# Gate and up projections of an FFN in seven block products for eight on two of three token groups, with the next pair's first two operands ahead of a round's down product

### What does this kernel compute?

```python
D_MODEL = 1024; SEQ = 1024; DEC_SEQ = 64; D_FF = 2816; DEPTH = 2
def rmsnorm(x, g):
    y = x * lax.rsqrt(jnp.mean(x * x, axis=-1, keepdims=True) + RMS_EPS)
    return y * g
def swiglu(h, wg, wu, wd):
    return (jax.nn.silu(h @ wg) * (h @ wu)) @ wd
for i in range(DEPTH):
    ...                                   # mixers
    x = x + concat(mixer outputs) @ w_out
    h = rmsnorm(x, norm_ffn_g[i])
    x = x + swiglu(h, ffn_w_gate[i], ffn_w_up[i], ffn_w_down[i])
y = rmsnorm(x, norm_final_g)
```

### What was edited?

On token groups 0 and 1 (384 tokens each), gate and up of one pair are taken as one product of a 2 by 2 arrangement of weight blocks (gate and up, by the two halves of the 1,024 input features) with a 2 by 2 arrangement of token blocks (the two halves, by the two groups). It is computed in seven block products, each of four k steps, with four sums of weight blocks for every pair (S1 to S4, by DVE) and four sums of token blocks made once for each FFN. Group 2 keeps its four block products. The weights pass as half tiles ("operands") through four places; three buffers hold the loaded tiles. A down product now follows every two pairs and is added over two hidden tiles at a time; the first two operands (A11, A12) of the next pair come ahead of it, except in the last round. The FFN code is written out without loops. The layout of w_d in memory is changed to match. Bank numbers and event names below are those of the diff; parts left out are marked.

```diff
-HID = 6
-FFN_GROUPS = [(0, FT % HID)] + [(k, HID) for k in range(FT % HID, FT, HID)]
+KH = KT // 2
+HID = 2
+ROUNDS = FT // HID
+PAIR_OPS, DOWN_OPS = 8, 4
+ROUND_OPS = HID * PAIR_OPS + DOWN_OPS
+LAYER_OPS = ROUNDS * ROUND_OPS
+ROUND_TILES = 2 * HID + 2
+OP_END = (2, 4, 5, 6, 7, 8, 9, 11)
+A11, A12, S2, S3, S1, A21, S4, A22 = range(PAIR_OPS)
+P1, E1, P2, E2, P6, P7, P5, F1, P3, F2, P4 = range(1, 12)
+G0_SUM, G2_DONE, G0_DONE, U1_SUM, G1_DONE, U1_DONE, U2_DONE, U0_SUM, U0_DONE = range(1, 10)
+BANK_A, BANK_B, BANK_D, BANK_E, BANK_F = range(5)
+DOWN_BANKS = (5, 6, 7, BANK_B)
+DOWN_ORDER = (1, 2, 0)
 NPB = 14
 PBW = 1 + SEQ + 1 + DEC
...
+        t_hi = at("t_hi", [P, 3, KH, 384], BIG0 + KT * tok, F32R)
+        t_lo = at("t_lo", [P, 3, KH, 384], BIG0 + KT * tok + 18432, F32R)
...
+        raw = [w_raw[0], w_raw[1], at("w_raw2", [P, KT, P], zc0)]
...
+        op_order = []
+        for r in range(ROUNDS):
+            for p in range(HID * r, HID * (r + 1)):
+                op_order += [("pair", p, op) for op in range(0 if p % HID or p == 0 else S2, PAIR_OPS)]
+            if r < ROUNDS - 1:
+                op_order += [("pair", HID * (r + 1), A11), ("pair", HID * (r + 1), A12)]
+            op_order += [("down", r, u) for u in range(DOWN_OPS)]
+        op_place = {op: i for i, op in enumerate(op_order)}
...
+        def operand_parts(i):
+            s, half = i % 4 // 2, i % 2
+            return w_hi[s][:, KH * half:KH * (half + 1), :], w_lo[s][:, KH * half:KH * (half + 1), :]
+        BLOCK_LIST = ([("h", k, 0) for k in range(KT)] + [("h", k, 2) for k in range(KT)]
+                      + [("h", k, 1) for k in range(KH, KT)] + [("t4", k, 1) for k in range(KH)])
+        N_BLOCKS = len(BLOCK_LIST)
+        TOKEN_ORDER = (1, 2, 0)
+        def sp_ffn(sp, layer):
+            s = S_IN[layer] + 1
+            for t in range(ROUNDS * ROUND_TILES):
+                n, slot = raw_tile(layer, t)
+                r, j = divmod(t, ROUND_TILES)
+                if t < 2:
+                    sp.wait_ge(sm["w_lo_ready"], bases[s] + KT - 1 + t)
+                elif t >= 3:
+                    old_r, old = divmod(t - 3, ROUND_TILES)
+                    if old < 2 * HID:
+                        last = pair_op(layer, HID * old_r + old // 2, A22 if old % 2 else S4)
+                    else:
+                        last = down_op(layer, old_r, 2 * (old - 2 * HID) + 1)
+                    sp.wait_ge(sm["operand_lo"], last + 1)
+                if j < 2 * HID:
+                    src = d[f"w_gu{layer}"][2 * HID * r + j, :, :, :]
+                else:
+                    src = d[f"w_d{layer}"][r, j - 2 * HID, :, :, :]
+                sp.dma_start(raw[slot][:, :, :], src).then_inc(raw_loaded[slot], 16)
+        def pe_block(pe, bank, parts, hi, lo, cn, first, last):
+            w_h, w_l = parts
+            out = PS[:, bank, 0:cn]
+            for k in range(KH):
+                pe.matmul(out, w_h[:, k, :], hi[:, k, :], start=first and k == 0, stop=False, skip_group_check=True)
+                pe.matmul(out, w_h[:, k, :], lo[:, k, :], start=False, stop=False, skip_group_check=True)
+                ins = pe.matmul(out, w_l[:, k, :], hi[:, k, :], start=False, stop=last and k == KH - 1,
+                                skip_group_check=True)
+            ins.then_inc(sm["pair_product"], 1)
+        def pe_pair(pe, layer, p, part):
+            q = layer * FT + p
+            low, high = slice(0, KH), slice(KH, KT)
+            def evacuated(step):
+                if q:
+                    pe.wait_ge(sm["pair_evac"], 9 * (q - 1) + step)
+            def blocks_ready(n):
+                if p == 0:
+                    pe.wait_ge(sm["block_lo"], layer * N_BLOCKS + n)
+            def tokens_ready(n):
+                if p == 0:
+                    pe.wait_ge(sm["token_lo"], layer * 3 * KH + 3 * (KH - 1) + n)
+            def h_block(bank, parts, k, g, first=True, last=True):
+                pe_block(pe, bank, parts, h_hi[:, k, token_cols(g)], h_lo[:, k, token_cols(g)], GROUPS[g][1], first, last)
+            def t_block(bank, parts, j, first):
+                pe_block(pe, bank, parts, t_hi[:, j, :, :], t_lo[:, j, :, :], 384, first, True)
+            if part == 0:
+                parts = pe_operand(pe, pair_op(layer, p, A11))
+                if p == 0:
+                    pe.wait_ge(sm["evac_done"], bases[S_IN[layer] + 2] * NG - 1)
+                evacuated(G1_DONE)
+                blocks_ready(KH)
+                h_block(BANK_A, parts, low, 0)
+                if p == 0:
+                    pe.wait_ge(sm["evac_done"], bases[S_IN[layer] + 2] * NG)
+                evacuated(G2_DONE)
+                blocks_ready(KT + KH)
+                h_block(BANK_E, parts, low, 2, last=False)
+                parts = pe_operand(pe, pair_op(layer, p, A12))
+                evacuated(G0_SUM)
+                if p % HID and layer * ROUNDS + p // HID:
+                    pe.wait_ge(sm["down_added"], (layer * ROUNDS + p // HID) * KT * NG)
+                blocks_ready(KT)
+                h_block(BANK_B, parts, high, 0)
+                blocks_ready(2 * KT)
+                h_block(BANK_E, parts, high, 2, first=False)
+                if p == 0:
+                    pe_stats(pe, 1 + 2 * layer)
+                return
+            parts = pe_operand(pe, pair_op(layer, p, S2))
+            pe.wait_ge(sm["first_copy"], 3 * q + 1)
+            tokens_ready(1)
+            t_block(BANK_A, parts, 1, False)
+            parts = pe_operand(pe, pair_op(layer, p, S3))
+            evacuated(U0_SUM)
+            tokens_ready(2)
+            t_block(BANK_D, parts, 2, True)
+            parts = pe_operand(pe, pair_op(layer, p, S1))
+            pe.wait_ge(sm["first_copy"], 3 * q + 2)
+            tokens_ready(3)
+            t_block(BANK_A, parts, 0, False)
+            parts = pe_operand(pe, pair_op(layer, p, A21))
+            evacuated(U2_DONE)
+            h_block(BANK_F, parts, low, 2, last=False)
+            parts = pe_operand(pe, pair_op(layer, p, S4))
+            pe.wait_ge(sm["first_copy"], 3 * q + 3)
+            blocks_ready(2 * KT + KH)
+            h_block(BANK_A, parts, high, 1, first=False)
+            parts = pe_operand(pe, pair_op(layer, p, A22))
+            h_block(BANK_F, parts, high, 2, first=False)
+            pe.wait_ge(sm["pair_evac"], 9 * q + U1_SUM)
+            blocks_ready(N_BLOCKS)
+            h_block(BANK_D, parts, low, 1, first=False)
+        def pe_down(pe, layer, r):
+            n = layer * ROUNDS + r
+            q = layer * FT + HID * r + HID - 1
+            def products(v, g, kk, parts):
+                w_h, w_l = parts
+                m = v // NG % 2
+                out = PS[:, DOWN_BANKS[v % 4], 0:GROUPS[g][1]]
+                hi, lo = hidden_hi_part(kk, g), hidden_lo_part(kk, g)
+                if v < NG:
+                    pe.wait_ge(sm["hid_lo_ready"], NG * (q - 1 + kk) + DOWN_ORDER.index(g) + 1)
+                pe.matmul(out, w_h[:, HID * m + kk, :], hi, start=kk == 0, stop=False)
+                pe.matmul(out, w_h[:, HID * m + kk, :], lo, start=False, stop=False)
+                return pe.matmul(out, w_l[:, HID * m + kk, :], hi, start=False, stop=kk == HID - 1)
+            def bank_free(v):
+                if r == 0 and v == 0:
+                    pe.wait_ge(sm["stat_read"], (2 + 2 * layer) * NG)
+                if v == 3:
+                    pe.wait_ge(sm["pair_evac"], 9 * (q + (r < ROUNDS - 1)) + G0_SUM)
+                if v >= 4 or (n and v != 3):
+                    pe.wait_ge(sm["down_added"], n * KT * NG + v - 3)
+            for u in range(DOWN_OPS):
+                parts = pe_operand(pe, down_op(layer, r, u))
+                for m in range(2):
+                    events = [(6 * u + NG * m + e, g) for e, g in enumerate(DOWN_ORDER)]
+                    if u == 0 and m == 0:
+                        for v, g in events:
+                            bank_free(v)
+                            products(v, g, 0, parts)
+                        for v, g in events:
+                            products(v, g, 1, parts).then_inc(sm["down_product"], 1)
+                        continue
+                    for v, g in events:
+                        bank_free(v)
+                        products(v, g, 0, parts)
+                        products(v, g, 1, parts).then_inc(sm["down_product"], 1)
+        def pe_ffn(pe, layer):
+            pe_pair(pe, layer, 0, 0)
+            for p in range(FT):
+                pe_pair(pe, layer, p, 1)
+                if p + 1 < FT:
+                    pe_pair(pe, layer, p + 1, 0)
+                if p % HID == HID - 1:
+                    pe_down(pe, layer, p // HID)
+        def act_operand(act, i):
+            layer, n = divmod(i, LAYER_OPS)
+            kind, p, op = op_order[n]
+            if n < 4:
+                act.wait_ge(sm["product_done"], (bases[S_IN[layer] + 1] + KT - 1 + n // 2) * NG)
+        def act_first_copy(act, layer, p):
```

(258 more changed lines are left out.)

304 lines of the change are left out of this document (158 added, 146 removed).

### What does the profiler show before the change?

The page is one execution under the profiler, slowest core; times in us unless marked ns, Lnnn a source line. Parts: engine busy times, 40 slices in busy tenths (PEclk is TensorE's granted clock), DMA queues, the critical chain, the costliest instruction groups (busy, mean ns, idle before and its releaser), DMA issues.

```text
span 2944.8 us, 58317 instructions
## 1 busy us (share of the span) xinstructions
PE 2779.7 (94%) x24001; PEld 2636.9 (90%) x24001; DVE 1166.2 (40%) x2252; ACT 752.5 (26%) x1449; POOL 830.8 (28%) x628
## 2 busy tenths in 40 slices
PE   7998888888999999999999999898999999999997
PEld 6997766665999999999999999666999999999997
DVE  5127677754242221111114699954232121221223
ACT  4013334427131121121122210455231211211211
POOL 2121000001543232232237322222632332332345
PEclk9999999999999999999999999999999999999999
DMA  6594000000311111111111211202111111111112
GB/s 155 60 63 46 4 4 3 3 23 6 107 37 35 58 41 45 43 46 42 49 39 47 105 49 52 82 1 83 43 40 46 44 38 55 43 36 50 43 41 77
DMA packets 54147, 138.67 MB, mean 47 GB/s; under 512 B 7392, under 2 KB 23392, under 8 KB 53728
## 3 DMA queue, kind: packets, MB, share of 16 engines
q1 hardware_dynamic: 53984, 136.31, 18.4%
HBM read 119.71 MB, written 16.59 MB: 46 GB/s over the span
## 4 chain that ended last, share of the span: by engine, by line
PE 79%; issue 7%; DVE 6%; ACT 3%; SPq 1%; POOL 1%; DMA 1%; POOLq 0%; DVEq 0%; ACTq 0%
PE PS L331 22%; PE PS L333 22%; PE PS L332 22%; PE PS L1513 1%; PE PS L986 1%; PE PS L1095 1%; SPq L1850 1%; DVE h_lo L503 1%; POOL w_lo L459 1%; PE PS L1580 1%; PE PS L1554 1%; PE PS L1107 1%; DVE xx L1441 1%; DMA w_raw<-in_w_oe 1%; PE PS L1110 1%
## 5 line engine op out<-in xcount | busy, mean ns | idle before, releaser
L331 PE MATMUL PS<-h_hi,w_hi 128*128 128x384 f32 (+1 forms) x3456 | 1133.8, 328 | 37.5 <-DVE h_lo L503 26.1
L332 PE MATMUL PS<-h_lo,w_hi 128*128 128x384 f32 (+1 forms) x3456 | 1131.7, 327 | 0.0
L333 PE MATMUL PS<-h_hi,w_lo 128*128 128x384 f32 (+1 forms) x3456 | 1131.5, 327 | 0.0
L459 POOL TENSOR_TENSOR w_lo<-w_raw,w_hi 128x1024 fp32r<-128x1024 f32 (+2 forms) x208 | 474.6, 2282 | 1081.3 <-ACT w_hi L425 1081.3
L331 PEld LDWEIGHTS PS<-h_hi,w_hi 128*128 128x128 f32 x3456 | 651.7, 189 | 40.0 <-issue 38.2
L332 PEld LDWEIGHTS PS<-h_lo,w_hi 128*128 128x128 f32 x3456 | 651.6, 189 | 0.3
L333 PEld LDWEIGHTS PS<-h_hi,w_lo 128*128 128x128 f32 x3456 | 651.6, 189 | 0.0
L425 ACT ACTIVATE w_hi<-w_raw 128x1024 fp32r<-128x1024 f32 (+2 forms) x208 | 201.9, 971 | 892.3 <-PE PS L333 855.5
L333 PE MATMUL PS<-hid_hi,w_lo 128*128 128x384 f32 (+1 forms) x1056 | 346.9, 328 | 0.0
L331 PE MATMUL PS<-hid_hi,w_hi 128*128 128x384 f32 (+1 forms) x1056 | 346.7, 328 | 0.0
L332 PE MATMUL PS<-hid_lo,w_hi 128*128 128x384 f32 (+1 forms) x1056 | 346.6, 328 | 0.0
(11 more groups left out here) (256 smaller groups left out, 2595.3 us busy)
## 6 DMA issues: line engine op xcount, KB each, us to landing
w_raw<-in_w_gu SPq DMA_DIRECT2D x88, 512.0 KB, 3.5
w_raw<-in_w_d SPq DMA_DIRECT2D x48, 384.0 KB, 3.1
w_raw<-in_w_e SPq DMA_DIRECT2D x20, 512.0 KB, 6.2
w_raw<-in_w_o SPq DMA_DIRECT2D x20, 512.0 KB, 3.5
x<-in_x SPq DMA_DIRECT2D x4, 1536.0 KB, 9.5
x_home<-x SPq DMA_DIRECT2D x1, 4352.0 KB, 13.2
w_raw<-in_w_oe SPq DMA_DIRECT2D x8, 512.0 KB, 6.6
w_raw<-in_w_d SPq DMA_DIRECT2D x16, 256.0 KB, 2.7
```

Of the source, the lines that this page charges most:

```text
L331: pe.matmul(out, w_h, a_h, start=k == 0, stop=False)
L332: pe.matmul(out, w_h, a_l, start=False, stop=False)
L333: last = pe.matmul(out, w_l, a_h, start=False, stop=k == kn - 1)
L459: pool.tensor_tensor(w_lo[slot][:, 0:kn, :], w_raw[slot][:, 0:kn, :], w_hi[slot][:, 0:kn, :].bitcast(F32), ALU.subtract).then_inc(sm["w_lo ...
```

### How long did it take before?

| | |
|---|---|
| time, median of 3 runs | 2952.89 us (2948.58 to 2965.92) |
| the profiled execution: its time, its span | 2946.56 us, 2944.8 us |
| PE busy, share of the span | 2779.7 us, 94% |
| DVE, ACT, POOL busy | 1166.2, 752.5, 830.8 us (40%, 26%, 28%) |
| share of the chain that ended last: PE, issue, DVE, ACT | 79%, 7%, 6%, 3% |
| DMA queues, share of 16 engines' span | 18.4% and 0.3% |

### What was expected?

The prediction took the FFN to be bound by TensorE's matmul pace: 2953 - 91 saved + 11 new waits + 26 at the edges = 2899, taken as 2896 us, range 2866 to 2935.

### Faster or slower?

The edit saved 1.7% of the run time.

The kernel after takes 2907.7 us as a median (2907.37 to 2909.06, 4 runs); the kernel before took 2958.4 us beside it (2948.58 to 2965.92, 4 runs). The ratio is 0.9828, with a 95% interval of 0.9808 to 0.9847: 50.7 us less. The profiled execution took 2908.01 us with a span of 2906.2 us. The two traces differ by less, 38.6 us, because the traced execution of before (2946.56 us) was faster than all four of its timed runs; what follows accounts for these 38.6 us.

A forecast was written before the change was run, and what follows sets the result against it.

The forecast's parts named there:

- The main cause: FFN rounds: 12 matmuls of 384 tokens fewer per pair at 0.173 us, 22 pairs in two layers, saving 91 us.
- New waits in the rounds: FFN rounds: in-order engines and only four operand places allowed 0.5 us a round, 11 us over 22 rounds.
- The forecast loads: Per pair with its share of down: POOL some 15 us, DVE about 15, ACT about 10, beside PE's 33.
- each last round: Last round of each layer's FFN: no operands ahead of its down product, so PE waits 4 us per layer.
- FFN starts: Start of each FFN: token sums, weight sums and low parts in one DVE queue add 6 us per layer.
- Layer 0's last down product: End of layer 0's FFN: the down product shares DVE and ACT with the next norm's h, costing 6 us.
- 37 us of losses: Whole kernel: 11 us of new waits in rounds and 26 us at the edges, set against the 91 us saved.
- The strongest way to a slower kernel: Every pair's evacuation, ACT copy and POOL split 2.6 us late: 114 us over 44 pairs, about 3000 us; slower: 0.06.

### Why was the prediction right?

**The main cause, forecast and shown.** The FFN's rounds are bound by the pace of TensorE's matmuls, and the change takes 528 of them away: 44 pairs by 12 matmuls by 0.173 us, 91 us. It was forecast from the spacing of matmuls in the timeline and the absence of idle time before them. With the twelve matmuls put back into each pair and nothing else changed, the kernel went from 2907.7 to 2993.2 us, and a round from 66.87 to 71.03 us. The other terms of the forecast of 2896 us were less exact, and that their sum came out near is in part luck, as the next paragraphs show.

**New waits in the rounds: 11 us forecast, none measured.** The prediction allowed 0.5 us a round because engines work in order and operands wait in four places. In the rounds, which are 66.87 us apart in both layers up to the last one, PE is busy for 66.87 of 66.87 us, with POOL at 31.6, DVE at 31.4 and ACT at 19.7. The forecast loads, 15, 15 and 10 us for a pair, were close. What keeps the rounds free of waits is the second half of the change: with the down product put ahead of the next pair's first two operands the kernel took 2982.2 us, slower than the 2956.3 of the kernel before, and PE waited 63 times for the last hidden parts. The prediction did not weigh this half by itself. It allowed 4 us for each last round, which has no next pair; the trace shows 4.3 us in layer 1 (1.6 ahead of the last round's first addition, and 24.3 us of additions for 21.6).

**FFN starts: 12 us forecast, about 14.5 measured.** Layer 1's FFN saved 34.9 of 45.7 us; without the 4.3 us of its last round some 6.5 us were lost at its start, and some 8 us in layer 0. As forecast, token sums, weight sums and low parts queue in DVE; PE waits four times there, in layer 0 for 11.8 us in all where it had waited 3.7. The two products ahead of the FFNs, beside which the token sums now run, took 3.9 us longer together, which the forecast left out.

**Layer 0's last down product: 6 us forecast, about 19 measured.** This is the term that was mis-sized. The step said that this down product "shares DVE and ACT with the next norm's h". It does, but the 6 us, for which the prediction gives no working, were far too few. Beside POOL's additions to the sum of squares an h_lo (the low part of the next norm's h) takes DVE 1.30 us for 0.61. The 24 additions to x took 33.7 us (21.6 in an ordinary round), and the next stage's first matmul waited 10.9 us for h_lo where it had waited 1.3; the stretch behind the FFN grew by 9.3 us. That is 12.1 and 9.3 us, less the 2.7 us that the additions of layer 1's last round lose too. With POOL's additions narrowed to one column, h_lo took 0.71 us, the additions 24.3 us and that wait 5.2 us. So POOL's operations account for about 13 of the 19 us; how the rest divides was not tested.

The kernel before had the same meeting of DVE and POOL in this place, its h_lo at 0.95 us on average over all shapes, and paid 1.3 us of waiting for it. What the change took away there is cover: a down product over six hidden tiles gave DVE 9.0 us for each feature tile, one over two hidden tiles has 3.0 us of matmuls for it, and DVE needs 4.9. This reading is of the two traces; no run went back to six hidden tiles.

In that round DVE is held up where it reads two tiles of SBUF and not where it reads one: the addition x<-PS,x of 384 tokens, with its other input in PSUM, takes 0.54 us there and 0.56 us in ordinary rounds. The Trainium skill, in "SBUF — State Buffer", section "Who interferes with whom", says that a DVE instruction with two SBUF inputs contends with a GpSimd instruction that reads SBUF, and one with at most one such input, outside DVE's 2-port modes, does not. The trace agrees, with 1.30 against 0.61 us for h_lo and 0.54 against 0.56 us for the addition.

**Not forecast.** The stretch ahead of the first FFN, whose code is the same, took 7.0 us longer in the trace of after, at a lower granted clock; the same code reached this point at 749.5 us, as before the change, in the kernel with POOL's additions narrowed, and at 756.6 us in the one with the matmuls put back. Why it differs was not tested. The two medians are 50.7 us apart and the two traces 38.6, since the kernel before varies from 2948.6 to 2965.9 us and its traced execution lay at 2946.6.

**What was luck.** Against the 91 us the forecast set 37 us of losses. The traces show about 46 in their place: none in the rounds, 14.5 at the FFN starts, 8.3 in the last rounds' own part, 19 at layer 0's last down product, 3.9 in the products ahead. The 11 us of waits that did not come nearly make up for the 13 us that were missing at layer 0's last down product. And by medians the saving looks 12 us larger than by the traces, because of how the kernel before varies.

The strongest way to a slower kernel, a chain of evacuation, copy and split that comes 2.6 us late at every pair, did not occur. A milder form of it, 2.8 to 4.4 us a round, is what the other order of the down product shows.

### What carries over to other kernels?

Where TensorE has no idle time in front of its matmuls, taking out matmuls pays at their start-to-start spacing, provided that the order of the work puts independent products between a result and its first use; here that order was worth 74.5 us and the arithmetic 85.5. Price the edges of a stage with times from the same neighbourhood of engines: here DVE's h_lo, with two inputs in SBUF, cost twice as much beside POOL's additions (1.30 for 0.61 us). Spare load averaged over a round says nothing of the one round in which two stages overlap, and where a change makes that round shorter, work that was hidden in it before comes out: here 3.0 us of matmuls for a feature tile had to cover what 9.0 us had covered.

### What did the runs show of the hardware?

The granted TensorE clock differs between executions in stretches whose code is the same. Before, and then after, in 640 to 690 us (columns as in the stretches above):

```profile
640.00:690.00 50.00, 42.91 (x302) 26.29 (x301) 24.79 (x124) 31.28 (x106) 5.02 (x17) 0.90 0.09 25
```

```profile
640.00:690.00 50.00, 42.34 (x246) 25.51 (x245) 21.81 (x106) 27.02 (x89) 4.09 (x14) 0.76 0.08 25
```

At 0.76 for 0.90 PE got through 246 matmuls for 302; the first addition of the next stage came 7.0 us later. This is attention, where PE is idle for 7 to 8 of these 50 us. Why the clock fell for longer in one execution was not tested.

Behind the wait of 10.9 us at the stage behind layer 0's FFN, which PE left at 1617.7 us, it resumed at half the clock (1.2 for 2.4 GHz). The stretches of after show:

```profile
1609.00:1623.00 14.00, 5.26 (x18) 5.29 (x19) 8.59 (x10) 4.99 (x8) 6.94 (x5) 0.52 0.83 323
1623.00:1640.00 17.00, 16.90 (x97) 15.89 (x96) 4.15 (x9) 6.24 (x11) 0.00 (x0) 1.00 0.16 63
```

The timeline of PE has matmuls 0.32 us apart from 1618.4 to 1622.6 us and 0.17 us apart from there on, so about 2 us were lost on top of the wait.
